# Dilated attention by token classes modulo 4, two attention units in a step, a new order of the projections, and 12 convolution taps moved from VectorE to TensorE

**Profile.** The page is one execution under the profiler, slowest core; times in us unless marked ns, Lnnn a source line. Parts: engine busy times, 40 slices in busy tenths (PEclk is TensorE's granted clock), DMA queues, the critical chain, the costliest instruction groups (busy, mean ns, idle before and its releaser), DMA issues.

```text
span 3250.6 us, 37641 instructions
## 1 busy us (share of the span) xinstructions
PE 2981.3 (92%) x13642; PEld 2349.7 (72%) x13642; DVE 1929.0 (59%) x2407; ACT 1436.9 (44%) x1795; POOL 115.4 (4%) x136
## 2 busy tenths in 40 slices
PE   8879999899799999999989799995999989899994
PEld 6558888777578887776757688884776757688883
DVE  6764332766463325444354799997544354799996
ACT  3332322334333323333342678784333342678783
POOL 0000000000000000000000101101000000101011
PEclk9989999999899999999978899997999979799997
DMA  6213323222223332421203899994321203799995
GB/s 223 78 39 100 94 88 109 81 83 65 86 71 96 95 99 75 126 65 49 59 1 129 301 417 413 416 413 185 122 65 46 66 1 120 295 416 416 414 412 200
DMA packets 112890, 538.49 MB, mean 166 GB/s; under 512 B 15056, under 2 KB 15440, under 8 KB 76048
## 3 DMA queue, kind: packets, MB, share of 16 engines
q1 hardware_dynamic: 94496, 467.34, 39.6%
q0 software_dynamic: 18288, 69.74, 5.5%
HBM read 487.58 MB, written 36.18 MB: 161 GB/s over the span
## 4 chain that ended last, share of the span: by engine, by line
PE 82%; DVE 8%; DVEq 3%; ACT 3%; issue 2%; DMA 2%; SPq 0%; ACTq 0%; POOL 0%; POOLq 0%
PE ps L2304 16%; PE ps L673 11%; PE ps L674 10%; PE ps L675 10%; PE ps L1134 10%; PE ps L2316 8%; PE ps L1526 4%; PE ps L1557 4%; PE ps L1544 2%; PE ps L1530 1%; PE ps L2294 1%; PE ps L783 1%; PE ps L1567 1%; DMA at_ring<-w_out 1%; DVE at_conv L958 1%
## 5 line engine op out<-in xcount | busy, mean ns | idle before, releaser
L2437 DVE TENSOR_TENSOR at_e_lo<-at_raw,at_e_hi 128x2048 fp32r<-128x2048 f32 x276 | 629.3, 2292 | 88.0 <-ACT at_e_hi L2380 88.0
L2380 ACT ACTIVATE at_e_hi<-at_raw 128x2048 fp32r<-128x2048 f32 x276 | 530.2, 1922 | 131.8 <-PE ps L2304 85.1
L673 PE MATMUL ps<-at_xh_hi,at_w_hi 128*128 128x512 f32 x736 | 297.3, 404 | 8.5 <-issue 8.5
L674 PE MATMUL ps<-at_xh_lo,at_w_hi 128*128 128x512 f32 x736 | 291.5, 396 | 0.0
L675 PE MATMUL ps<-at_xh_hi,at_w_lo 128*128 128x512 f32 x736 | 291.2, 396 | 0.0
L673 PE MATMUL ps<-at_high_hi,at_w_hi 128*128 128x512 f32 x704 | 276.2, 392 | 5.8 <-DVE at_high_lo L1253 5.8
L674 PE MATMUL ps<-at_high_lo,at_w_hi 128*128 128x512 f32 x704 | 275.8, 392 | 0.0
L675 PE MATMUL ps<-at_high_hi,at_w_lo 128*128 128x512 f32 x704 | 275.8, 392 | 0.0
L2304 PE MATMUL ps<-at_e_hi,at_xs_hi 128*128 128x512 f32 x736 | 237.9, 405 | 5.9 <-DVE at_eh L2449 4.6
L2304 PE MATMUL ps<-at_e_lo,at_xs_hi 128*128 128x512 f32 x736 | 229.5, 393 | 0.0
L2304 PE MATMUL ps<-at_e_hi,at_xs_lo 128*128 128x512 f32 x736 | 229.3, 393 | 0.0
(11 more groups left out here) (373 smaller groups left out, 5281.5 us busy)
## 6 DMA issues: line engine op xcount, KB each, us to landing
at_raw<-w_up SPq DMA_DIRECT2D x184, 1024.0 KB, 7.8
at_raw<-w_down SPq DMA_DIRECT2D x92, 1024.0 KB, 7.5
at_ring<-w_job SPq DMA_DIRECT2D x92, 512.0 KB, 3.6
ys_d<-at_ey POOLq DMA_DIRECT2D x48, 512.0 KB, 8.2
at_ring<-w_gate SPq DMA_DIRECT2D x44, 512.0 KB, 3.6
at_ring<-w_up SPq DMA_DIRECT2D x44, 512.0 KB, 3.6
at_ring<-w_down SPq DMA_DIRECT2D x40, 512.0 KB, 3.6
at_ring<-w_out SPq DMA_DIRECT2D x32, 512.0 KB, 3.8
```

The costliest lines, as they stand in the source:

```text
L673: e.matmul(out_, hi, rhs_hi, start=start, stop=False)
L674: e.matmul(out_, hi, rhs_lo, start=False, stop=False)
L2380: e.activation(e_hi[:, slot, :], raw[:, raw_slot, :], ACT.Copy).then_inc(rounded, 1)
L2437: e.tensor_tensor(e_lo[:, slot, :], raw[:, raw_slot, :], e_hi[:, slot, :].bitcast(F32), ALU.subtract)\
```

**Timings so far.**

| what | value |
|---|---|
| median of 3 runs | 3248.48 us (3241.75 to 3249.85) |
| the profiled execution: its own time | 3252.37 us |
| the profiled execution: span of its trace | 3250.6 us |
| TensorE, mean granted clock | 0.945 |
| TensorE busy | 2981.3 us (92%) |
| VectorE, ScalarE, GpSimd busy | 1929.0, 1436.9, 115.4 us |
| stage 1: first projection to the output product | 614.95 to 858.35 us |
| second and third attention stage: first projection to first product of the tail | 1297.66 to 1709.50 us, 2274.95 to 2689.19 us |

**Computes.**

```python
n_keys = window // dil + 1
idx = qpos[:, None] - dil * jnp.arange(n_keys)[None, :]
z = jnp.einsum('bqhd,bqnhd->bhqn', qb, kb).astype(jnp.float32) * scale
p = jnp.exp(z - m); den = jnp.sum(p, -1, keepdims=True)
outs.append(jnp.einsum('bhqn,bqnhd->bhqd', p / den, vb)); lses.append(m + jnp.log(den))
...
mix = jax.nn.softmax(jnp.stack(lses), axis=0)
```

**Patch.**

- **Classes modulo 4.** Dilated queries, keys and values of branches 1 and 2 are stored in class order (token 4i + r at place 128r + i), queries of branch 0 in that order within each block of 128. A query row of class r then meets only keys of class r: a score product has 32 query rows and 32(qb + 1) keys, once for each of four classes and two branches, and writes its own 32 partitions. All three branches of a unit fit one bank of at most 512 columns. Branch 2 still masks three of four keys.
- One mask matmul covers several pieces (`M_WIDE`, and 256 columns for the other kinds); a dilated unit has one row maximum and one exponential; its probabilities are transposed in four blocks or three, and copied in two copies by one engine; the value product has eight matmuls of 128 columns for the classes and four for the band.
- **Order.** The kinds come as dil 0 and 1, mla, dil 2 and 3, fox, sb. Steps of scores are written out (`SCORES1`, `SCORES2`), with two units in many steps, and a unit is turned in the step after its scores. There are 4 score banks in all stages. Stage 1 has 25 steps (units 18 to 23 in steps 21 to 23), a 16-head stage 35 (14 units in steps 11 to 17, 8 in 20 to 23, 6 in 27 to 29, 6 in 30 to 33).
- The job lists change: values come later in stage 1, `fox` jobs (22 to 25) come before their values (26, 27), `sb` jobs (28 to 31) before theirs.
- Value transposes come after the turns, scores and an early product. Latent jobs come two in a step (steps 8 to 11). ScalarE takes the square root of step 4 ahead of `forget_gates`.
- **Convolution.** `TAPS2` is 11: twelve taps of tile 2 become matmuls with `diag2`, whose buffer now overlaps `gb`, so that GpSimd loads `gb` after the first convolution product.

```diff
-TAPS2 = 23
+TAPS2 = 11
...
+KINDS2 = [("dil", (0, 1)), ("mla", (0, 1)), ("dil", (2, 3)), ("fox", (0, 1)), ("sb", (0, 1))]
+SCORES1 = [3 + u for u in range(18)] + [21, 21, 22, 22, 23, 23]
+SCORES2 = [11 + u // 2 for u in range(14)] + [20 + u // 2 for u in range(8)] + [27 + u // 2 for u in range(6)] + \
+    [30, 30, 31, 32, 32, 33]
...
+LATE_A = {7 + n: n for n in range(4)} | {11 + n: 8 + n for n in range(4)}
+EARLY_A = {8 + n: 4 + n for n in range(4)}
...
+            def dilated_score(unit):
+                rows, pair, slot = slice(64 * (unit.who % 2), 64 * (unit.who % 2) + 64), unit.who // 2, unit.banks[0].slot
+                wide, band, middle, end = dilated_columns(unit.qb)
+                q, k = dilated_tile("dq", 0, pair), dilated_tile("dk", 0, pair)
+                e.matmul(ps[:, slot, band:middle], q[rows, quarter(unit.qb)],
+                         k[rows, P * (unit.qb + 1) - (middle - band):P * (unit.qb + 1)], start=True, stop=False)
+                for first, br in ((wide, 2), (middle, 1)):
+                    q, k = dilated_tile("dq", br, pair), dilated_tile("dk", br, pair)
+                    for r in range(4):
+                        at_, n = P * r, QUAD * (unit.qb + 1)
+                        e.matmul(ps[QUAD * r:QUAD * (r + 1), slot, first:first + n],
+                                 q[rows, at_ + n - QUAD:at_ + n], k[rows, at_:at_ + n], start=False, stop=False)
...
+                    blocks = [(at_, P) for at_ in range(band, middle, P)] + [(wide, n), (middle, n)]
+                    for j, (at_, cols) in enumerate(blocks):
+                        m = e.transpose(ps[0:cols, slot, quarter(j)], prob[:, slot, at_:at_ + cols], ident)
...
+            def dilated_product(head):
+                for br in (2, 1):
+                    for r in range(4):
+                        e.matmul(in_block(ps[0:65, O_BANK, :])[:, :, r, :], vtok[:, r, V_DIL + 4 * br + head.who, :],
+                                 pt_class[:, 2 - br, :, QUAD * r:QUAD * (r + 1)], start=br == 2 and r == 0, stop=False)
...
             for step in range(s.steps):
-                u = unit_at(s, step)
-                if ("v", step - 1) in s.aux:
-                    turn_values(step - 1)
-                if u is not None:
+                for u in s.turn_at.get(step, []):
                     turn(u)
                 for v in s.score_at.get(step, []):
                     score(v)
-                if step - 1 in s.product_at:
-                    tally(s.product_at[step - 1])
+                if step in s.product_a:
+                    product(s.product_a[step])
+                if ("v", step - 1) in s.aux:
+                    turn_values(step - 1)
+                if step - 1 in s.product_b:
+                    tally(s.product_b[step - 1])
+                if not first_block and step in EARLY_A:
+                    latent_job(EARLY_A[step])
                 if step < len(s.jobs):
                     project(step)
...
                 if step == 4:
-                    forget_gates()
                     e.wait_ge(aux_full, s.aux["sum", 0] + 1)
                     e.activation(inv[:, 0, 0:2 * QB], ps[:, AUX_BANK, 0:2 * QB], ACT.Sqrt,
                                  bias=consts[:, C_EPS2:C_EPS2 + 1]).then_inc(aux_free, 1)
+                    forget_gates()
...
         def fox_sp(e, s):
-            e.wait_ge(scored, s.u0 + 16)
+            e.wait_ge(scored, s.u0 + 22)
+            e.wait_ge(o_full, s.h0 + 6)
             e.sem_inc(fox_go, 1)
-            e.wait_ge(evicted, s.j0 + 28)
+            e.wait_ge(evicted, s.j0 + 26)
...
                 if step + 3 < len(s.jobs):
                     job_load(e, s, step + 3)
-                if step == 29 and not is_first(s):
+                if step == 26 and not is_first(s):
                     fox_sp(e, s)
```

More of the change, by code:

```diff
@@ L171 @@
     banks: list
+    qb: int = 0
     first: int = 0
-    issue: int = -1
+    owner: int = -1
     act: int = 0
@@ L339, in stage_of, with value_step @@
     return s
+def value_step(s, head):
+    if head.kind == "mla":
+        return max(x for x, n in LATE_A.items() if n >= 8)
+    if head.kind == "diff":
+        return s.jobs.index(("v", head.who))
+    first = {"dil": V_DIL + 8 + head.who - head.who % 2, "fox": V_FOX + 2 * head.who, "sb": V_SB + 2 * head.who}[head.kind]
+    return next(t for t, (what, i) in enumerate(s.jobs) if what == "v" and i[0] == first)
 def build(nc, a, out):
```

468 lines of the change are left out of this document (257 added, 211 removed).

**Forecast.** TensorE, busy 92% of the span, was taken as the bound, by its work, stillness or slow clock. Convolution -9.8, two 16-head stages -52 and stage 1 -15 made -77 us, to 3171 us; range 3115 to 3225.

**Outcome.** The edit saved 2.7% of the run time.

The changed kernel takes 3158.24 us (median, 3152.9 to 3167.86) against 3249.07 us beside it on the same chip, 90.8 us less; the ratio of the two means is 0.9729, 95% interval 0.9701 to 0.9756. The forecast was 3171 us, 77 less.

What follows compares the result with a forecast made beforehand.

Steps and rivals of the forecast that it cites:

- Convolution, 9.8: Taps moved from VectorE to TensorE use up TensorE's 19.1 us wait behind the convolution: -9.8 us, bounds -8 and -11.
- Dilated head, 12.9 us: TensorE's time for one dilated head falls from 18.7 to 12.9 us, saving 23.3 us a 16-head stage.
- each overlaps its neighbour by one pass: Dilated class products priced from the spread's matmuls in alternate halves: 3.1 us a head, between 2.4 and 3.8.
- Value transposes, 5.7 a 16-head stage and 5.3 in stage 1: TensorE's value transposes, placed behind turns and scores, no longer wait for data: those amounts saved.
- Root of step 4, -2 a stage: TensorE's 3.9 us wait for VectorE's inverse, blamed on ScalarE's `forget_gates` ahead of the root, shrinks: -2 us.
- `fox`, +12: In step 27 of a 16-head stage, scores wait 9.5 us for late small DMAs, plus some 2.5 at low clock.
- Steps without a projection, -30: A 16-head stage drops its twelve steps without a projection, losing 30 us of stillness and slow clock.
- Stage 1, -15: Stage 1 gains 5.3 us from value transposes and 22 from its end, against 12.5 of new waits: -15 us.
- it goes better: Rival for the whole kernel: passes overlap fully and waits are half those counted; 3130 us, chance 0.15.
- Short matmuls do not overlap: Rival on dilated class products: 0.107 us for every record, 30 us more in all; 3201 us, chance 0.10.
- The waits take the place of the steps: Rival: copies and VectorE's chain cost 2.5 us in each two-unit step, about 45 us back; 3216 us, chance 0.18.
- The clock falls: Rival: 1.2 GHz during class units, steps 11 to 24, 77 us a stage or more; slower, chance 0.05 with excess waits.

Runs made afterwards that it cites:

- e7: The changed kernel with the 12 convolution taps back on VectorE (`TAPS2` 23 in place of 11); 3175.71 us.
- e5: The changed kernel with class products reordered, so that two in a row write the same quarter of the partitions; 3161.01 us.
- e6: The changed kernel with every class product issued twice, for timing alone since its scores differ from the reference; 3167.13 us.
- e8: The changed kernel with value-tile transposes again at the head of their step, ahead of turns, scores and products; 3171.40 us.
- e9: The changed kernel with `forget_gates` again ahead of the step 4 square root on ScalarE; 3159.37 us.
- e1: The changed kernel with the 16 small `fox` DMAs split and issued in steps 24 and 25 in place of 26; 3135.19 us.
- e3: The changed kernel with fox and sb units scored one a step, five more steps in each 16-head stage; 3176.29 us.
- e4: The changed kernel with stage 1's last units scored one a step, three more steps without a projection; 3168.69 us.
- e10: e1 with stage 1's first unit scored in step 4 in place of 3, its last eight two a step from step 20; 3133.86 us.
- e11: e10 with TensorE issuing an early spread behind the same step's value product in place of ahead of it; 3124.13 us.
- e12: e11 with the early spread behind the product in the 16-head stages alone, not in stage 1; 3125.73 us.

**Why the prediction was right or wrong.**

- **Convolution, 9.8:** 11.4 and, in e7, 11.6. Right, even a little above the bound of 11. VectorE's part was read well: it lets TensorE go on 0.9 us after the last tap.
- **Dilated head, 12.9 us:** measured 10.4, so 8.3 us saved a head, beyond the stated bound of 6.5. This is the step of the sum that was mis-sized: the class products at 3.1 us and their change of shape at 0.8, 3.9 together, took 1.66. The step that failed is the reading of the spread, "each overlaps its neighbour by one pass". The spread writes two halves, so twofold overlap is all that it can show; with four quarters it is fourfold (e5, e6). It accounts for 2.2 of the 2.5 us, the masks (1.3 for 1.5) and transposes for the rest. Four heads and two stages are 20 us. The value product at 3.3, the band and the 0.2 us of a change were right.
- **Value transposes, 5.7 a 16-head stage and 5.3 in stage 1:** right in size in the first (the waits that came back in e8 are 5.9, the stages 6.0 and 5.3 longer), wrong in stage 1, where the wait passed to the turns. The prediction did ask what follows them, but looked for it in the aux bank and not in VectorE's mix.
- **Root of step 4, -2 a stage:** the wait, 3.9 us in the first 16-head stage and 2.4 in the second, is gone whole, and by VectorE's order; ScalarE's was not needed (e9). The prediction named the wrong engine.
- **Latent jobs, +2.8:** right; four waits of 0.68 to 0.83 us stand in steps 8 to 11.
- **`fox`, +12, a wait of 9.5 us and 2.5 of clock:** the wait is 9.6, released by the DMA as said. Taken away it gave 10.8, nearly all of it stillness; the 2.5 of clock did not come back (e1).
- **Steps without a projection, -30, against +20.3 of other waits (four banks 10, `sb` 4, values and tail 5.3, start 1):** the parts were not measured one by one. Together they can be told: a 16-head stage gained 34.3 us on average, 33.3 of it in the dilated heads, so all the rest came to -1, where -2.7 was forecast (-5.7 - 2 - 30 + 2.8 + 12 + 20.3). Within this rest stillness rose by 7.2 us a stage, from 23.1 to 30.3, and the cost of the clock fell by as much, from 23.5 to 16.2. The norm sums, which before had the largest wait of such a stage (10.6 us for ScalarE's squares), wait 2.7 us now, and `fox` is the largest. e3 shows that the steps do cost, 2 us for each put back.
- **Stage 1, -15:** measured -12.4. The end gave 11.3 (e4) where -22 + 12.5 = -9.5 was forecast, the values nothing, 3.8 us of work went that the sum had put at nothing, and a wait of 3.6 us ahead of the first score, 1.5 before, was not foreseen. The score stood right behind the second job's rotation before as well; but that rotation now ends 22.5 us after the start of the stage in place of 20.8, and the transposes of a value tile no longer lie ahead of the score.
- **Rivals.** Of "it goes better" the first half came true, the overlap, and the second did not: the rest of a 16-head stage is within 2 us of the forecast. "Short matmuls do not overlap" is refuted by e5 and e6. "The waits take the place of the steps" named the right releasers but about twice their size: without those of `fox` and the latent jobs some 18 us of waits are left in a 16-head stage, at most 1.1 for each of its 16 two-unit steps. "The clock falls" is refuted: up to the `fox` wait the stage runs at 0.98, and the class products of all 32 dilated units take the full-speed times.

So the direction and the mechanism were right. The span was missed by 18 us: 20 gained beyond the sum by the dilated heads, 1.6 by the convolution and 2.7 in stretches that the change leaves alone, less 2.6 of stage 1 and some 3.4 of the rest of the 16-head stages. All but the first are within the scatter of one trace.

**What to carry to other kernels.**

When a price is taken from the nearest row, ask which resource that row could show: matmuls in two halves of the array can't tell what four quarters do. A small DMA batch that waits for the last of several results should be cut so that the early part is issued behind the early results; here that was worth 0.7% by the medians, and merely putting the batch ahead in its queue 0.1%, which is not clear of zero. When two traces of one kernel differ, split a stage into stillness, work at full speed and slow clock before a cause is sought. Before an order is credited with a gain, look for every engine whose queue the change reorders: the wait for the root went away by a line that neither the description of the change nor the prediction named.

**What the runs showed of the hardware.**

- Products of 64 rows into 32 partitions run in all four quarters at once, also when two in a row go to the same quarter: 0.15 us + a quarter's own work, down to 16 ns a record (e5, e6).
- The slow clock did not go with the wait. Around the wait of 9.6 us 17 of 31.2 us stood at 1.2 GHz (0.73 in that window); without the wait these read 2.4 GHz, yet the stage gained only 10.8 us, and the clock cost it 16.2 us as before. Stages with the same instructions differ by up to 6 us in length in the traces of the changed kernel and its neighbours, 7.5 in stage 1 of e10 and e12, while their work at full speed agrees within 0.7 us.
- A small DMA that landed 2.0 us after its issue took 4.0 to 6.7 us when it was issued beside or behind GpSimd's load of `gb`, itself 5.2 to 7.0 us long (stage 1 of e10 against the changed kernel, e11 and e12).
